# Expert activations turned by VectorE alone, with down weights laid out to match

## The diff under test

VectorE turns the activations itself. Its transpose works on blocks of 32 by 32. Up to sixteen instructions of 32 partitions by 256 elements read every eighth feature of a 256-wide slice and write it, turned, to the partition quarter that it belongs to. After that, partition p holds features 8p to 8p+7, instead of p, 128+p, 256+p and so on. The down weights are fetched in the same order: partition p holds rows 8p to 8p+7, and a 1 MB piece brings two neighbouring rows (8 KB) to each partition. TensorE's transposes and both copies are gone, and the gate and up matmuls of a job run in one piece.

```
-                    w_v = w_down[0].rearrange("e (q c p) n -> e q p c n", c=2, p=P)[:, q]
+                    w_v = w_down[0].rearrange("e (p k) n -> e p k n", k=KD)[:, :, 2 * q:2 * q + 2]
                     sp.dma_start(ring[GUP + q], w_v[ds(e, 1)].rearrange("a p c n -> p (a c) n")).then_inc(d_dn[q], 16)
...
         def down(pe, kind, u, order_):
-            pe.wait_ge(aT_act, u + 1)
-            pe.wait_ge(aT_dve, u + 1)
+            pe.wait_ge(aT_ready, u + 1)
             pe.wait_ge(y_biased, u + 1)
...
                         for j in range(2):
-                            mm = pe.matmul(ps[6][HT * j:HT * j + HT, :], aT[:, k % 4, HT * (k // 4):HT * (k // 4) + HT],
-                                           w[:, j * BANK:(j + 1) * BANK],
+                            mm = pe.matmul(ps[6][HT * j:HT * j + HT, :], aT[:, k, 0:HT], w[:, j * BANK:(j + 1) * BANK],
...
-                            mm = pe.matmul(ps[7][QR * j:QR * j + QR, 0:QW], aT[:, 4 + k % 2, QR * (k // 2):QR * (k // 2) + QR],
+                            mm = pe.matmul(ps[7][QR * j:QR * j + QR, 0:QW], aT[:, k, HT:HT + QR],
...
-        def turn(pe, src, n, first=0):
-            for k in range(first, n):
-                mm = pe.transpose(psT[:, k * P:(k + 1) * P], src[:, k * P:(k + 1) * P], ident[:, :])
-            return mm
...
                             t, on_ = typ_of(pe, typ_c), ord_of(pe, ord_c, wait_c)
-                            by_kind(pe, t, lambda kind: gate_up(pe, kind, u, on_, 0, KD // 2))
+                            by_kind(pe, t, lambda kind: gate_up(pe, kind, u, on_, 0, KD))
                             tp, op_ = typ_of(pe, typ_p), ord_of(pe, ord_p, wait_p)
-                            with pe.If(tp > 0):
-                                pe.wait_ge(act_ready, u + 1)
-                                by_kind(pe, tp, lambda kind: turn(pe, ub, JOB_KINDS[kind][2] // P, JOB_KINDS[kind][1] // P).then_inc(act_turned, 1))
-                                pe.nop()
-                            by_kind(pe, t, lambda kind: gate_up(pe, kind, u, on_, KD // 2, KD))
                             job_row(pe, [typ_n, ord_n], u + 2)
                             by_kind(pe, tp, lambda kind: down(pe, kind, u, op_))
...
-                        with act.If(typ_of(act, typ_p) > 0):
-                            act.wait_ge(act_turned, u + 1)
-                            act.copy(aT[:, 0:4].rearrange("p k n -> p (k n)"), ps[4]).then_inc(aT_act, 1)
...
                 mm.then_inc(g_biased, 1)
+                dve.wait_ge(aT_ready, u + 1)
...
+        def by_feature(ap):
+            return ap.rearrange("p (i b) -> p b i", b=KD)
...
+            def turn_part(p0, p1, q0, t, c):
+                return dve.transpose(aT[q0:q0 + p1 - p0, :, QR * t:QR * t + QR],
+                                     by_feature(ub[p0:p1, c:c + QW]))
+
+            def turn_act(kind):
+                if kind == 4:
+                    for t in range(4):
+                        for a in range(4):
+                            mm = turn_part(QR * t, QR * t + QR, QR * a, t, QW * a)
+                if kind in (2, 3):
+                    for t in range(2):
+                        for a in range(4):
+                            of = HT * (a // 2) + QR * t
+                            mm = turn_part(of, of + QR, QR * a, t, QW * (a % 2))
+                if kind in (1, 3):
+                    mm = turn_part(0, P, 0, 2, BANK)
+                mm.then_inc(aT_ready, 1)
...
                         with dve.If(tp > 0):
-                            dve.wait_ge(act_turned, u + 1)
-                            dve.tensor_copy(aT[:, 4:8].rearrange("p k n -> p (k n)"), ps[5]).then_inc(aT_dve, 1)
+                            dve.wait_ge(act_ready, u + 1)
+                            settle(dve)
+                            by_kind(dve, tp, turn_act)
```

More of the change, by code:

```diff
@@ L312, in layer @@
             sem("g_biased"), sem("sg_ready"), sem("u_clipped"), sem("ug_ready"), sem("act_ready"))
-        act_turned, aT_act, aT_dve = sem("act_turned"), sem("aT_act"), sem("aT_dve")
+        aT_ready = sem("aT_ready")
         y_dve, y_stored, yq_stored, yb_free = sem("y_dve"), sem("y_stored"), sem("yq_stored"), sem("yb_free")
@@ L974, in job_lists @@
                 mm.then_inc(half_mm, 1)
-            pe.nop().then_inc(act_turned, 1)
             pe.wait_ge(tab_ready, 16)
@@ L1205, in _ @@
             act.activation(ev, ev, ACT.Exp).then_inc(top_exp, 1)
-            act.nop().then_inc(aT_act, 1)
             act.wait_ge(tab_ready, 16)
@@ L1705, in _ @@
             turn_rows_in()
-            dve.nop().then_inc(aT_dve, 1)
+            dve.nop().then_inc(aT_ready, 1)
             dve.nop().then_inc(act_ready, 1)
```

## The program it belongs to

```
def expert_block(args):
    tok, e = args
    xb = xt[tok]
    gate = jnp.minimum(xb @ w_gate[e] + b_gate[e], SWIGLU_LIMIT)
    up = jnp.clip(xb @ w_up[e] + b_up[e], -SWIGLU_LIMIT, SWIGLU_LIMIT)
    act = (up + 1.0) * gate * jax.nn.sigmoid(SWIGLU_ALPHA * gate)
    return act @ w_down[e] + b_down[e]
```

## The kernel as it stood

| | |
|---|---|
| time, median of 3 runs | 2355.92 us (2355.53 to 2364.61) |
| span of the profiled execution | 2352.5 us |
| TensorE matmul busy | 2191.9 us (93%) |
| VectorE busy | 1021.4 us (43%) |
| ScalarE busy | 466.7 us (20%) |
| GpSimd busy | 444.8 us (19%) |
| chain that ended last | PE 85%, DVE 7%, DMA 3%, issue 2% |
| whole-job matmuls, gate and up (L605) | 645.7 us |
| whole-job matmuls, down (L633) | 323.5 us |
| VectorE copy of the turned activations (L1792) | x49, 33.9 us |
| ScalarE copy of the turned activations (L1217) | x49, 28.7 us |

### One profiled run, no edit

The page is one execution under the profiler, slowest core; times in us unless marked ns, Lnnn a source line. Parts: engine busy times, 40 slices in busy tenths (PEclk is TensorE's granted clock), DMA queues, the critical chain, the costliest instruction groups (busy, mean ns, idle before and its releaser), DMA issues.

```text
span 2352.5 us, 33568 instructions
## 1 busy us (share of the span) xinstructions
PE 2191.9 (93%) x9959; PEld 1018.7 (43%) x9960; DVE 1021.4 (43%) x1587; ACT 466.7 (20%) x624; POOL 444.8 (19%) x417
## 2 busy tenths in 40 slices
PE   5889999879968999999999899999999999999995
PEld 3444444464544444443443344444443444444442
DVE  3575754465775243444334243423253333222235
ACT  2334434331220111111111111111111111111113
POOL 0010100001231122222222132312213222122110
PEclk9989999889968999999999999999999999999997
DMA  8222221012252776889489999747899558897644
GB/s 330 84 67 69 89 72 36 1 73 84 89 214 91 240 296 213 298 291 400 135 284 399 355 354 407 256 158 246 297 376 349 204 174 297 291 324 240 214 128 154
DMA packets 168969, 510.55 MB, mean 217 GB/s; under 512 B 16434, under 2 KB 51002, under 8 KB 167770
## 3 DMA queue, kind: packets, MB, share of 16 engines
q1 hardware_dynamic: 153802, 474.25, 53.9%
q0 software_dynamic: 15120, 35.67, 6.9%
HBM read 480.51 MB, written 31.46 MB: 218 GB/s over the span
## 4 chain that ended last, share of the span: by engine, by line
PE 85%; DVE 7%; DMA 3%; issue 2%; ACT 1%; SPq 1%; DVEq 0%; POOL 0%; POOLq 0%
PE psall L605 27%; PE psall L633 14%; PE psall L609 10%; PE psall L776 10%; PE psall L637 5%; PE psall L614 4%; PE psall L764 3%; PE psall L887 2%; PE psall L881 2%; DMA arena<-in_w_down_dram 2%; PE psall L674 1%; PE psall L743 1%; DMA arena<-in_x_dram 1%; PE psall L642 1%; DVE arena L1423 1%
## 5 line engine op out<-in xcount | busy, mean ns | idle before, releaser
L605 PE MATMUL psall<-arena 128*128 128x512 f32 x1472 | 645.7, 597 | 27.5 <-issue 22.3
L605 PEld LDWEIGHTS psall<-arena 128*128 128x128 f32 x1472 | 278.6, 191 | 373.0 <-issue 373.0
L633 PE MATMUL psall<-arena 128*128 128x512 f32 x736 | 323.5, 598 | 4.8 <-DVE arena L1792 3.2
L609 PE MATMUL psall<-arena 128*64 128x512 f32 x1152 | 258.5, 600 | 8.9 <-DVE arena L1629 3.7
L1618 DVE STREAM_TRANSPOSE arena<-arena 128x1024 f32<-128x1024 f32 x49 | 61.0, 1246 | 453.6 <-PE psall L605 276.5
L776 PE MATMUL psall<-arena 128*128 128x512 f32 (+1 forms) x608 | 246.5, 563 | 0.7 <-ACT arena L1037 0.7
L633 PEld LDWEIGHTS psall<-arena 128*128 128x128 f32 x736 | 139.5, 191 | 183.3 <-issue 183.3
L1217 ACT COPY arena<-psall 128x512 f32<-128x512 f32 x49 | 28.7, 586 | 792.1 <-PE psall L674 792.1
L1792 DVE COPY arena<-psall 128x512 f32<-128x512 f32 x49 | 33.9, 692 | 323.3 <-PE psall L674 323.1
L776 PEld LDWEIGHTS psall<-arena 128*128 128x128 f32 x608 | 116.5, 192 | 120.6 <-issue 116.3
L1220 ACT ACTIVATE arena<-arena 128x1024 f32<-128x1024 f32 x49 | 51.8, 1057 | 582.5 <-DVE arena L1626 582.5
(11 more groups left out here) (319 smaller groups left out, 2098.6 us busy)
## 6 DMA issues: line engine op xcount, KB each, us to landing
arena<-in_w_gate_dram SPq DMA_DIRECT2D x128, 1024.0 KB, 6.5
arena<-in_w_up_dram SPq DMA_DIRECT2D x128, 1024.0 KB, 8.6
arena<-in_w_down_dram SPq DMA_DIRECT2D x128, 1024.0 KB, 8.9
arena<-in_w_ada_dram SPq DMA_DIRECT2D x16, 1024.0 KB, 5.3
arena<-in_w_ada_dram SPq DMA_DIRECT2D x4, 2048.0 KB, 14.2
arena<-in_w_in_dram SPq DMA_DIRECT2D x16, 512.0 KB, 4.0
arena<-in_x_dram SPq DMA_DIRECT2D x2, 2048.0 KB, 28.4
arena<-in_w_out_dram SPq DMA_DIRECT2D x1, 4096.0 KB, 14.1
```

The lines of the kernel that those rows point to most:

```text
L605: mm = pe.matmul(ps[2 * g + s], xT[:, k, :], w[:, s * BANK:(s + 1) * BANK], start=(k == 0), stop=(k == KD - 1))
L609: mm = pe.matmul(ps[2 * g][HT * j:HT * j + HT, :], xT[:, k, 0:HT], w[:, j * BANK:(j + 1) * BANK], start=(k == 0), stop=(k == KD - 1), skip ...
L633: mm = pe.matmul(ps[6 + s], aT[:, k, :], w[:, s * BANK:(s + 1) * BANK], start=(k == 0), stop=(k == KD - 1))
```

## Expected

The prediction took TensorE to set the time in the expert loop. Its terms, -41 - 2 + 16 + 6 = -21 us, with a microsecond or so given back, led to 2336 us, range 2316 to 2354.

## Timing with the edit

New time over old: 1.0238, so slower.

The kernel became slower. The median went from 2359.02 us (2355.53 to 2364.61, 4 runs) to 2416.47 us (2412.19 to 2417.95, 4 runs): ratio 1.0238, 95% interval 1.0217 to 1.0259. The forecast was 2336 us, range 2316 to 2354.

A forecast was written before the change was run, and what follows sets the result against it.

The forecast's parts named there:

- TensorE sets the time, and what leaves it comes off the end: Expert loop: removing 280 transposes from 800 us on saves 40.8 us busy time, plus 2.5 us waiting for VectorE.
- VectorE's transposes cost 0.4 us each, 6.5 us for a whole job: VectorE's sixteen 32x256 transposes replace one 0.69 us copy: 6.5 us per whole job, 3.2 per half, 0.4 per quarter.
- this way to the other side: Strongest counter-case: strided reads make each transpose cost 0.8 us, a whole job's turn 13 us, the time about 2385 us.
- Hidden under a whole or half job, not under a quarter one; 16 us in all: Next job's gate-up matmuls hide the turn, except at six whole jobs before quarter jobs: waits of 2 or 5 us.
- At the end I had +6 us: Last down matmuls, with nothing to hide the turn, wait 6.5 us instead of for a 0.69 us copy: +6.
- A microsecond or so of the gain is lost again where the loop waits for weights: Loop stretches that wait for weights give back a microsecond or so of the saving.
- The 8 KB stretches are worth 0 to 5 us: Down weights arrive in 8 KB instead of 4 KB stretches; only two loop stretches wait for them, gaining 0 to 5 us.
- -43: Forecast saving on TensorE: -41 us for the transposes and -2 us for their wait for VectorE.
- +22: Forecast cost of late turned activations: +16 us at whole jobs before quarter jobs and +6 us at the end.
- +1: Forecast loss of a microsecond or so in the stretches that wait for weights.

## Looking back

### Why the prediction was wrong

The main cause of the slower time is that VectorE's transposes deliver the turned activations too late, and TensorE, the engine that sets the time, waits for them. With a single transpose a job in place of up to sixteen, and the gate and up matmuls in two halves, the kernel took 2328.6 us. With all transposes, and nothing else changed, it took 2396.9 us: 68.3 us for the turn. The change took only 27.4 us off (2328.6 against 2356.0 us before), and cost another 19.6 us by a side effect. I forecast 2336 us, some 20 us faster. It was 2416.5 us, 57.5 us slower than the 2359.0 us measured beside it, 60.5 us slower than the 2356.0 us measured beside those two kernels.

- **"TensorE sets the time, and what leaves it comes off the end": the mechanism was right, the term too large.** I took 40.8 us for the 280 transposes from their row of busy time, and 2.5 us for one wait. In the timeline eight of them made a whole job's gate-up phase 0.88 us longer (28.42 us with them, 27.54 without): 0.11 us each and not 0.146, or some 31 us for 280, because a transpose's recorded time overlaps the matmuls beside it. The kernel with the turn nearly gone everywhere and two halves gained 27.4 us; TensorE was busy 33.7 us less there, but idle longer, 2.4 us of it in waits for weights.

- **"VectorE's transposes cost 0.4 us each, 6.5 us for a whole job": wrong, and the first half of the largest error.** They took 0.632 us each, 10.3 us for a whole job. I had taken the price from operations that read neighbouring elements, and these read every eighth. With the reads made dense and nothing else changed, one took 0.436 us and the kernel 2386.3 us instead of 2416.5: 30.1 us come from the stride, the rest of the turn's cost does not. I had named this way to the other side, with 0.8 us each and 2385 us in all. The true price was lower than in that case and the time still higher, so the price of a late turn was too low even at 0.8 us, and the gate and up matmuls in one piece were not in it.

- **"Hidden under a whole or half job, not under a quarter one; 16 us in all": mostly the right place, wrong size.** (2 us five times and 5 once make 15, not 16.) Whole jobs before quarter jobs waited 6.3 to 8.6 us each, six times, 42.8 us in all, where I had 2 to 5. In one of them VectorE began 3.0 us after the down matmuls before and turned for 10.3 us, against 7.1 us of TensorE work: the wait of 6.3 us is that difference. Three whole jobs before half jobs (1.8 to 4.1 us) and a 96-row job before a quarter one (2.3 us) waited too, where I had none. At the end I had +6 us; from the end of the gate-up before to the last down matmuls it became 20.6 us instead of 11.0 (2340.6 to 2361.2, before 2289.0 to 2300.0), +9.6 us. A kernel with one transpose a job and two halves took 10.9 us there, so the rise is the turn. All waits of down matmuls for the turn come to 69.8 us; with the weights on time, in the kernel with two halves, to 74.5 us.

- **A cost that I left out: the clock.** Behind the eight waits of 4.1 to 16.9 us for the turn, TensorE's granted clock was 0.50 (1.2 GHz) over the first 2 us, behind the shortest of them 0.75, and the next 32 down matmuls took 15.7 to 16.7 us; behind the waits of 1.8 and 1.9 us it was 1.00 and they took 14.0. Over the execution the 736 down matmuls of whole jobs took 339.7 us where they had taken 323.5. A wait of 6.3 us thus costs some 8 us. Even with dense reads, waits of 3.1 us were followed by 32 matmuls in 15.5 to 15.7 us. The last job is no part of the rise: its down matmuls took 16.6 us before and 16.7 after. From the kernel with the turn nearly gone to the one with all of it, both with two halves, the matmuls took 13.0 us more.

- **"A microsecond or so of the gain is lost again where the loop waits for weights": wrong, by a step of the diff that I did not look at.** In the result these waits rose from 11.2 to 19.9 us. I read the gate and up matmuls in one piece as a mere consequence of taking the transposes from their middle. In a job of 96 rows the split had let the first weight pieces go some 7 us earlier (fetched 8.7 us behind the first matmul of the job, in one piece 15.6). With the two halves put back alone the time fell from 2416.5 to 2396.9 us and the waits for weights from 19.9 to 1.6 us, and with one transpose a job the time fell from 2345.4 to 2328.6 us and the waits from 25.2 to 13.6 us. That the later fetch is what makes the waits is the reading that fits; no run moved it alone. A part of this is a pause of 3.2 us ahead of the first down matmuls, which is there in one piece and not in two halves; what it waits for stays open.

- **"The 8 KB stretches are worth 0 to 5 us": the low end held.** With the new layout of the down weights alone the kernel took 2356.8 us against 2357.1 (ratio 0.9996, 0.9986 to 1.0007).

Three errors went the same way: a saving read from overlapping busy time (-43 against -27), a late operand priced by too short a duration and without the clock behind it (+22 against +68), and a reordering that I did not look at (+1 against +20).

### What to carry to other kernels

When work moves from the busiest engine to an idle one, what counts is not the idle share of the second engine but the time between its last input and the moment the first needs the result, at the shortest stage in between; price the wait with the slower clock behind it, and take off what the wait hides (here 12 us of waits for weights). Take the duration of an operation from a row with the same stride, not only the same size. And when a loop is fused or split, look at what each piece releases and when, since a transfer may hang on it.

### What the runs showed of the hardware

- The same transpose of 32 by 256 float32 on VectorE took 0.436 us reading neighbours and 0.632 us reading every eighth element, and 128 partitions cost as much as 32: with the stride 0.643 us (16 of 128x256), with dense reads 0.445 us. The dense one of 128x1024 took 1.246 us, so I estimate 0.27 us for each further 256 elements and some 0.18 us that each instruction costs whatever its size.
- In these traces, behind idle times of TensorE between 3.1 and 16.9 us ahead of whole-job down matmuls, the granted clock was 0.50 to 0.80 over the next 2 us, and 32 float32 matmuls of 128x512 took 15.4 to 17.1 us; behind waits of 1.0 to 1.9 us it was 1.00 and they took 14.0.
- With the down weights in stretches of 8 KB instead of 4 KB the whole kernel moved the same 510.55 MB in 152,585 packets instead of 168,969, and the layout alone moved the time by nothing that can be measured.
